# One stage of a hybrid decoder step: small operands turned on TensorE and channels in two halves in the RG-LRU

### Which function is being tuned?

```python
def _rglru(u_raw, gate, conv_buf, h0, W, l):
    B, L, _ = u_raw.shape
    cw = W['lru_conv_w'][l]
    xp = jnp.concatenate([conv_buf.astype(u_raw.dtype), u_raw], axis=1)
    u = W['lru_conv_b'][l] + xp[:, 0:L] * cw[0]
    for j in range(1, LRU_CONV):
        u = u + xp[:, j:j + L] * cw[j]
    ub = u.reshape(B, L, LRU_BLOCKS, LRU_WIDTH // LRU_BLOCKS)
    r = jax.nn.sigmoid(jnp.einsum('blnc,ncd->blnd', ub, W['lru_wa'][l]).reshape(B, L, LRU_WIDTH) + W['lru_ba'][l])
    i = jax.nn.sigmoid(jnp.einsum('blnc,ncd->blnd', ub, W['lru_wx'][l]).reshape(B, L, LRU_WIDTH) + W['lru_bx'][l])
    log_a = -LRU_C * r.astype(F32) * jax.nn.softplus(-W['lru_lambda'][l].astype(F32))
    a = jnp.exp(log_a)
    b = jnp.sqrt(-jnp.expm1(2.0 * log_a)) * (i * u).astype(F32)
    b = b.at[:, 0].add(a[:, 0] * h0.astype(F32))
    _, h = lax.associative_scan(_lin_comb, (a, b), axis=1)
    y = h.astype(u_raw.dtype) * jax.nn.gelu(gate)
    return y, xp[:, L:], h[:, -1]
```

### What was edited?

The 36 rows of the small operands come in seven DMAs as rows of 256 channels, issued from ACT's queue; PE transposes them into columns in PSUM, and DVE copies them to SBUF. The new states go the opposite way: DVE gathers 36 columns, PE transposes them, ACT copies them out of PSUM and issues four DMAs. The block-diagonal weights are loaded from ACT's queue instead of SP's. Each half has its own semaphores: the convolution waits for its own half's loads, and the gates, the two activations behind them, the products, the square root, the scan, the output product and the store follow half by half. The square of `gate` and the square of `a` are done on ACT, the second as an Exp with twice the rate into a tile of its own. The sample part of each half is issued ahead of the prompt part. The removed lines are those of the function printed above.

```diff
...
 def stage_lru(nc, I, O, S, K):
...
     NCOL = 416
...
+    NP_ = T // NCOL
+    R_H0, R_CW, R_VEC, NROWS = 3 * NB, 4 * NB, 4 * NB + 4, 4 * NB + 8
+    F_S, F_H, F_HS, NFIN = 3, 3 + 3 * NB, 4 + 3 * NB, 4 + 4 * NB
     with Room(nc, "lru") as r:
...
+        xp, xs = r.sb("xp", [P, 2, 3 + L]), r.sb("xs", [P, 2, NB, 3 + NT])
+        gate, u, a, a2, inp, th, h = (r.sb(n, [P, 2, T]) for n in ("gate", "u", "a", "a2", "inp", "th", "h"))
         wa = r.sb("wa", [P, 2, 2, P])
...
+        rows, cols = r.sb("rows", [NROWS, GW]), r.sb("cols", [P, 2, NROWS])
+        rate = {n: r.sb("rate_" + n, [P, 2]) for n in ("abs", "exp", "ln", "floor", "sum", "log", "neg", "twice")}
+        carry = r.sb("carry", [P, 2, NB])
+        fin, frow = r.sb("fin", [P, 2, NFIN]), r.sb("frow", [NFIN, GW])
+        p_g, p_t, p_f = r.ps("p_g", [P, 4, 512]), r.ps("p_t", [P, 512]), r.ps("p_f", [P, 512])
...
         @block.sync
         def _(sp):
+            for c in range(2):
+                f = slice(R_UX + c * P, R_UX + (c + 1) * P)
+                sp.dma_start(xs[:, c, :, 3:], S["feat"][f, L:T].rearrange("p (b t) -> p b t", t=NT)).then_inc(xs_loaded[c], 16)
+                sp.dma_start(xp[:, c, 3:3 + L], S["feat"][f, 0:L]).then_inc(x_loaded[c], 16)
+            for c in range(2):
+                sp.dma_start(gate[:, c, :], S["feat"][R_UG + c * P:R_UG + (c + 1) * P, :]).then_inc(g_loaded[c], 16)
+            for c in range(2):
+                sp.wait_ge(y_done, c + 1)
+                sp.dma_start(S["group"][G_LRU + c * P:G_LRU + (c + 1) * P, :], th[:, c, :]).then_inc(stored, 16)
+            sp.wait_ge(stored, 16 * 6)
...
+        @block.tensor
+        def _(pe):
+            pe.wait_ge(rows_loaded, 16 * 7)
+            for c in range(2):
+                last = nc.tensor.transpose(p_t[:, c * P:c * P + NROWS], rows[:, c * P:(c + 1) * P], K["ident"][0:NROWS, 0:NROWS])
+            last.then_inc(turned, 1)
+            pe.wait_ge(w_loaded, 128)
             n = 0
             for c in range(2):
...
+                pe.wait_ge(mixed, c + 1)
+                for k in range(NP_):
                     for g in range(2):
                         if n >= 4:
                             pe.wait_ge(gate_out, n - 3)
                         nc.tensor.matmul(p_g[:, n % 4, 0:NCOL], wa[:, g, c, :], u[:, c, k * NCOL:(k + 1) * NCOL],
                                          start=True, stop=True).then_inc(gated, 1)
                         n += 1
+            pe.wait_ge(fin_ready, 2)
+            for c in range(2):
+                last = nc.tensor.transpose(p_f[0:NFIN, c * P:(c + 1) * P], fin[:, c, :], K["ident"][:])
+            last.then_inc(fin_turned, 1)
...
         @block.scalar
         def _(act):
             s = nc.scalar
             step = Steps(act, as_)
...
+            nc.scalar.preload_act_table_set(LN_EXP)
+            at = 0
+            for name, n in (("state_lru_conv", 3 * NB), ("state_lru_h", NB), ("lru_conv_w", 4)):
+                src = I[name].rearrange("b j w -> (b j) w") if name == "state_lru_conv" else I[name]
+                act.dma_start(rows[at:at + n, :], src).then_inc(rows_loaded, 16)
+                at += n
+            for name in ("lru_conv_b", "lru_ba", "lru_bx", "lru_lambda"):
+                act.dma_start(rows[at:at + 1, :], I[name].unsqueeze(0)).then_inc(rows_loaded, 16)
+                at += 1
...
+            act.wait_ge(zeroed, 1)
+            for g, name in enumerate(("lru_wa", "lru_wx")):
+                for k in range(4):
+                    half = HD * (k % 2)
+                    act.dma_start(wa[half:half + HD, g, k // 2, half:half + HD], I[name][k]).then_inc(w_loaded, 16)
+            act.wait_ge(lam_ready, 1)
+            step(s.activation(rate["exp"][:], rate["abs"][:], ACT.Exp, scale=-1.0))
+            s.activation(rate["ln"][:], rate["exp"][:], ACT.Ln, bias=1.0).then_inc(ln_done, 1)
+            for c in range(2):
+                act.wait_ge(g_loaded[c], 16)
+                s.activation(h[:, c, :], gate[:, c, :], ACT.Square, scale=0.044715 ** 0.5).then_inc(squared, 1)
             n = 0
             for c in range(2):
...
+                for k in range(NP_):
+                    for dst, v in ((a, 1), (inp, 2)):
                         act.wait_ge(gated, n + 1)
                         s.activation(dst[:, c, k * NCOL:(k + 1) * NCOL], p_g[:, n % 4, 0:NCOL], ACT.Sigmoid,
...
+                                     bias=cols[:, c, R_VEC + v:R_VEC + v + 1]).then_inc(gate_out, 1)
                         n += 1
...
+                act.wait_ge(gate_out, n)
+                act.wait_ge(rates, 1)
+                s.activation(th[:, c, :], a[:, c, :], ACT.Tanh, scale=rate["neg"][:, c:c + 1]).then_inc(tanh_done, 1)
+                act.wait_ge(cubed, c + 1)
+                s.activation(h[:, c, :], h[:, c, :], ACT.Sigmoid, scale=1.5957691216057308).then_inc(sig_done, 1)
+            act.wait_ge(tanh_done, 2)
             for c in range(2):
...
+                step(s.activation(a2[:, c, :], a[:, c, :], ACT.Exp, scale=rate["twice"][:, c:c + 1]))
+                s.activation(a[:, c, :], a[:, c, :], ACT.Exp, scale=rate["log"][:, c:c + 1]).then_inc(exp_done, 1)
             for c in range(2):
...
+                act.wait_ge(prod_done, c + 1)
+                s.activation(th[:, c, :], th[:, c, :], ACT.Sqrt).then_inc(root_done, 1)
+            act.wait_ge(fin_turned, 1)
+            step(s.activation(frow[:], p_f[0:NFIN, 0:GW], ACT.Copy))
+            act.dma_start(O["lru_conv_p"], frow[0:F_S, :]).then_inc(stored, 16)
+            act.dma_start(O["lru_conv_s"].rearrange("b j w -> (b j) w"), frow[F_S:F_H, :]).then_inc(stored, 16)
+            act.dma_start(O["lru_h_p"].unsqueeze(0), frow[F_H:F_HS, :]).then_inc(stored, 16)
+            act.dma_start(O["lru_h_s"], frow[F_HS:NFIN, :]).then_inc(stored, 16)
...
         @block.vector
         def _(dve):
             v = nc.vector
             step = Steps(dve, vs)
             v.memset(wa[:], 0.0).then_inc(zeroed, 1)
...
+            v.memset(xp[:, :, 0:3], 0.0)
+            dve.wait_ge(turned, 1)
+            step(v.tensor_copy(cols[:], p_t[:, 0:2 * P].rearrange("p (c n) -> p c n", c=2)[:, :, 0:NROWS]))
+            lam = cols[:, :, R_VEC + 3]
+            v.scalar_tensor_tensor(out=rate["abs"][:], in0=lam, scalar=-1.0, in1=lam, op0=ALU.mult,
+                                   op1=ALU.max).then_inc(lam_ready, 1)
+            v.tensor_scalar(rate["floor"][:], lam, -1.0, 0.0, ALU.mult, ALU.max)
+            for c in range(2):
+                step(v.tensor_copy(xs[:, c, :, 0:3], cols[:, c, 0:R_H0].rearrange("p (b j) -> p b j", j=3)))
             for c in range(2):
                 us = u[:, c, L:T].rearrange("p (b t) -> p b t", t=NT)
+                dve.wait_ge(xs_loaded[c], 16)
+                dve.wait_ge(x_loaded[c], 16)
                 for j in range(4):
...
+                    w = cols[:, c, R_CW + j:R_CW + j + 1]
                     if j == 0:
...
+                        bias = cols[:, c, R_VEC:R_VEC + 1]
+                        v.tensor_scalar(us, xs[:, c, :, 0:NT], w, bias, ALU.mult, ALU.add)
+                        step(v.tensor_scalar(u[:, c, 0:L], xp[:, c, 0:L], w, bias, ALU.mult, ALU.add))
                     else:
...
+                        v.scalar_tensor_tensor(out=us, in0=xs[:, c, :, j:j + NT], scalar=w, in1=us, op0=ALU.mult, op1=ALU.add)
+                        step(v.scalar_tensor_tensor(out=u[:, c, 0:L], in0=xp[:, c, j:j + L], scalar=w, in1=u[:, c, 0:L],
                                                     op0=ALU.mult, op1=ALU.add))
...
+                dve.sem_inc(mixed, 1)
+                if c == 0:
+                    dve.wait_ge(ln_done, 1)
+                    step(v.tensor_tensor(rate["sum"][:], rate["floor"][:], rate["ln"][:], ALU.add))
+                    v.tensor_scalar(rate["log"][:], rate["sum"][:], -8.0, None, ALU.mult)
+                    v.tensor_scalar(rate["twice"][:], rate["sum"][:], -16.0, None, ALU.mult)
+                    v.tensor_scalar(rate["neg"][:], rate["sum"][:], 8.0, None, ALU.mult).then_inc(rates, 1)
+                v.tensor_copy(fin[:, c, 0:F_S], xp[:, c, L:L + 3])
+                v.tensor_copy(fin[:, c, F_S:F_H].rearrange("p (b j) -> p b j", j=3), xs[:, c, :, NT:NT + 3])
             for c in range(2):
+                dve.wait_ge(squared, c + 1)
+                v.scalar_tensor_tensor(out=h[:, c, :], in0=h[:, c, :], scalar=1.0, in1=gate[:, c, :], op0=ALU.add,
+                                       op1=ALU.mult).then_inc(cubed, 1)
+            for c in range(2):
+                dve.wait_ge(gate_out, 2 * NP_ * (c + 1))
+                step(v.tensor_tensor(inp[:, c, :], inp[:, c, :], u[:, c, :], ALU.mult))
+                dve.wait_ge(sig_done, c + 1)
+                step(v.tensor_tensor(gate[:, c, :], gate[:, c, :], h[:, c, :], ALU.mult))
+            for c in range(2):
+                dve.wait_ge(exp_done, c + 1)
+                dve.wait_ge(tanh_done, c + 1)
```

(106 more changed lines are left out.)

### Where does the old version spend its time?

The page is one execution under the profiler, slowest core; times in us unless marked ns, Lnnn a source line. Parts: engine busy times, 40 slices in busy tenths (PEclk is TensorE's granted clock), DMA queues, the critical chain, the costliest instruction groups (busy, mean ns, idle before and its releaser), DMA issues. The chain is left out here.

```text
span 5002.8 us, 54879 instructions
## 1 busy us (share of the span) xinstructions
PE 3983.9 (80%) x18587; PEld 2898.5 (58%) x18587; DVE 2016.0 (40%) x3049; ACT 1427.9 (29%) x2333; POOL 643.2 (13%) x1000
## 2 busy tenths in 40 slices
PE   8999866999956514398645997555999999999997
PEld 6778634555635402295522443333878878888876
DVE  3031157777657652303221322334344344344333
ACT  3131133444445320000001222223234243243233
POOL 1010003545630003202001010011000000000000
PEclk9999958999976757655557997767999999999999
DMA  4233213111110145424125320145233333333222
GB/s 145 80 120 101 76 32 81 41 28 39 31 55 26 42 9 114 121 68 130 42 61 160 101 87 31 47 142 173 93 106 133 99 105 131 103 121 101 76 77 77
DMA packets 322278, 425.77 MB, mean 85 GB/s; under 512 B 101200, under 2 KB 222836, under 8 KB 320580
## 3 DMA queue, kind: packets, MB, share of 16 engines
q1 hardware_dynamic: 250632, 287.48, 19.6%
q0 software_dynamic: 36928, 117.14, 7.5%
q10 hardware_dynamic: 34496, 18.24, 1.3%
HBM read 340.35 MB, written 84.76 MB: 85 GB/s over the span
## 5 line engine op out<-in xcount | busy, mean ns | idle before, releaser
L2960 PE MATMUL ff_p<-ff_h,ff_wl 128*128 128x512 f32 x1024 | 402.9, 393 | 24.5 <-DVE ff_wl L3168 17.4
L3168 DVE TENSOR_TENSOR ff_wl<-ff_w_raw,ff_w 128x2048 fp32r<-128x2048 f32 x128 | 293.5, 2293 | 309.8 <-ACT ff_w L3056 308.9
L3021 PE MATMUL ff_p<-ff_w,ff_yl 128*128 128x512 f32 x1024 | 404.0, 395 | 11.5 <-DVE ff_yl L3178 9.9
L3021 PE MATMUL ff_p<-ff_wl,ff_yh 128*128 128x512 f32 x1024 | 400.8, 391 | 0.0
L2960 PE MATMUL ff_p<-ff_hl,ff_w 128*128 128x512 f32 x1024 | 400.6, 391 | 0.0
L2960 PE MATMUL ff_p<-ff_h,ff_w 128*128 128x512 f32 x1024 | 400.4, 391 | 0.0
L3021 PE MATMUL ff_p<-ff_w,ff_yh 128*128 128x512 f32 x1024 | 400.3, 391 | 0.0
L1490 ACT ACTIVATE att_e<-att_p 128x512 f32<-128x512 f32 (+3 forms) x432 | 205.7, 509 | 309.2 <-PE att_p L1378 307.0
L3056 ACT ACTIVATE ff_w<-ff_w_raw 128x2048 fp32r<-128x2048 f32 x128 | 244.7, 1911 | 150.4 <-PE ff_p L3021 113.2
L1542 DVE TENSOR_REDUCE att_mx<-att_p 128x1 f32<-128x512 f32 (+3 forms) x432 | 229.9, 572 | 85.0 <-PE att_p L1409 60.4
L3178 DVE TENSOR_TENSOR ff_yl<-ff_y,ff_yh 128x512 fp32r<-128x512 f32 x256 | 171.3, 689 | 199.9 <-ACT ff_yh L3070 199.9
(11 more groups left out here) (713 smaller groups left out, 7529.0 us busy)
## 6 DMA issues: line engine op xcount, KB each, us to landing
ff_w_raw<-in_w_ff SPq DMA_DIRECT2D x128, 1024.0 KB, 5.3
att_raw<-scratch_feat SPq DMA_DIRECT2D x72, 256.0 KB, 4.1
scratch_feat<-proj_f SPq DMA_DIRECT2D x68, 256.0 KB, 2.0
proj_w_raw<-in_w_in POOLq DMA_DIRECT2D x24, 512.0 KB, 4.1
smp_fox_vb<-in_cache_fox_kv ACTq DMA_DIRECT2D x96, 128.0 KB, 2.5
proj_w_raw<-in_w_in POOLq DMA_DIRECT2D x40, 256.0 KB, 3.9
proj_x<-in_x_prompt POOLq DMA_DIRECT2D x16, 512.0 KB, 4.3
smp_fox_kb<-in_cache_fox_kv SPq DMA_DIRECT2D x64, 128.0 KB, 2.4
```

The lines of the kernel that those rows point to most:

```text
L2960: last = mm(p[:, bank, :], lhs(a, c), b[:, c, :], start=(c == 0 and a is wl), stop=(c == KC - 1 and a is w and b is h))
L3021: last = mm(bank, a[:, v % NY, cols], b[:, U % 2, o:o + 512], start=(q == 0 and s == 0 and a is yl), stop=(q == UB - 1 and s == 3 and a is ...
L3168: v_.tensor_tensor(wl[:, U % 2, :], w_raw[:, U % 2, :], w[:, U % 2, :].bitcast(F32), ALU.subtract).then_inc(w_lo, 1)
```

### How long did it take before?

| what | before |
|---|---|
| time, median of 3 runs | 5004.77 us (5001.44 to 5007.13) |
| profiled execution, its own time | 5004.3 us |
| profiled execution, span | 5002.8 us |
| mean granted clock of PE | 0.845 |
| PE busy in the span | 3983.9 us (80%) |
| DVE busy in the span | 2016.0 us (40%) |
| ACT busy in the span | 1427.9 us (29%) |
| packets of DMA in the span | 322278, of these under 512 B 101200 |
| packets of DMA in 1725 to 1905 us | 25189, of these under 512 B 24001 |

### What was expected?

The prediction took the stage between two barriers as DMA-bound at both ends, with DVE and ACT taking turns between; 163.5 - 84 = 79.5 us go, so 5004.8 - 79.5 = 4925 us, range 4913 to 4938.

### Faster or slower?

Change in run time: -1.6%.

The median is 4924.6 us (4922.6 to 4928.0, four runs) against 5003.1 us before (4997.9 to 5007.1, four runs): a ratio of 0.9844, 95% interval 0.9827 to 0.9861, 78.5 us less.

What follows compares the result with a forecast made beforehand.

Steps and rivals of the forecast that it cites:

- What is saved in the stage comes off the span in full: Stage alone between two barriers, 163.5 us: savings inside shorten the span in full, since nothing of the next stage starts earlier.
- Two ends of the stage are DMA, the tail behind stores in four-byte pieces: Stage's ends before the change: DVE idle 23.5 us for small operands; no engine computes for 52.6 us after the last product.
- The convolution starts at about 10.5 us after the stage's start, in place of DVE's release at 24.1: Stage's start: seven row loads, a transpose and a copy let the convolution start at about 10.5 us instead of 24.1.
- ACT sets the pace of the middle, last Exp near 55 us, last product near 78 us: Stage's middle: ACT's gates, activations and table load put last Exp near 55 us; DVE's products and scans end near 78.
- The last store lands 5 us later: Stage's end: the last store of 1 MB, with nothing queued ahead, lands about 5 us after the last product.
- The stage takes 84 us: Whole stage after the change: about 84 us in place of 163.5, so 79.5 us go.
- The way to the other side, a lower clock: PE's mean granted clock falls from 0.845 to 0.820, time about 5045 us; slower by over 0.2% given chance 0.015.

### Why was the prediction right?

The forecast was 4925 us, and 4924.6 were measured, against 5003.1 before. The main cause is that the stage no longer ends on stores in pieces of four bytes: with the outputs alone sent as rows turned on TensorE, the kernel took 4963.8 us against 5006.1, and the tail of the stage, from the end of the last scan to the next stage, fell from 57.3 to 12.0 us. The other parts are smaller: the inputs alone as rows gave 4999.2 us, the halves and squares alone 4989.0 us.

- *What is saved in the stage comes off the span in full.* It holds within the scatter of the rest: the stage shrank by 83.1 us, the profiled span by 78.6. The rest of the kernel is the same program in all eight profiles and took 4839.2 us (before) to 4846.0 us, 4843.8 in the changed one (span less stage); the profile before is the lowest of them. Nothing was given back by a mechanism that a run shows.
- *Two ends of the stage are DMA, the tail behind stores in four-byte pieces.* Shown. With as many stores but half of their pieces the tail was 39.9 us in place of 57.3; with the same pieces in 12 stores instead of 22 it was 49.3; as rows 12.0. So the pieces and the number of stores both count; their shares aren't separated. Per channel 36 new values went out, 36 x 256 = 9216 pieces, and 40 came in, 10240. Together that is 19456, close to the 20139 packets under 512 B that the profile lost. The Trainium skill, "DMA: Bandwidth & Descriptors", Rules for kernel authors, says that an access pattern with a strided last dimension becomes one descriptor an element; the count of packets agrees.
- *The convolution starts at about 10.5 us after the stage's start, in place of DVE's release at 24.1.* It started at 8.2. The forecast put this down to the rows alone. With the inputs alone as rows it started at 16.3 us, behind a wait for the load of `gate`; the rest comes from the wait for each load by itself.
- *ACT sets the pace of the middle, last Exp near 55 us, last product near 78 us.* Measured 52.8 (1788.26 - 1735.51) and 76.1 us (1811.63 - 1735.51). The terms that the forecast names don't add up to its marks: 10.5 and 9.5 us to the first matmul, 13 of gates, 16 of activations and a table load of 1.3 make 50.3, not 55, and from there four half products and two scans make 17.8 us up to the last product, not 23. From the first matmul to the last Exp the stage took 35.2 us, of which ACT was busy for 29.0 and waited 5.3 for matmuls; from there to the last product it took 23.4, with one more half product of 2.3 us, a wait of 0.9 for a square root and some small instructions besides the named terms. So the 5 us that each mark holds without a name were a margin; that they fit is luck as far as the forecast goes.
- *The last store lands 5 us later.* Measured 4.3 us.
- *The stage takes 84 us.* It took 80.4, mostly because the convolution started 2.3 us earlier than forecast; and 4.3 us followed on the last product, where the marks of 78 and 84 leave 6. That the total fits to half a microsecond is in part chance: 3.6 us more were saved in the stage than forecast, and the rest of the profiled execution was 4.6 us longer than in the profile before, which is inside its scatter.
- *The way to the other side, a lower clock.* The mean granted clock went from 0.845 to 0.850; it didn't happen.

### What carries over to other kernels?

Where a stage ends on a barrier, look at the stretch between its last busy engine and the next stage's first instruction: here it was 53 us of 163, and storing 36 values a channel as rows took 45 us off. Gather such values, turn them on the matrix engine and store rows; count pieces and DMAs, not bytes. Give each load its own semaphore once the slow small ones are gone: it was worth 8 us here, and no run had it with the small ones in place. Overlap halves where two engines take turns (about 16 us here); which of the two did the squares mattered little (2 us).

### What did the runs show of the hardware?

- The time that a DMA's issue holds SP's queue follows neither its pieces nor its bytes. A load of 1024 pieces of four bytes took 0.49 us, one of 384 pieces 0.49 to 2.17 us, a store of 128 pieces 0.36 us ahead of the others and 3.72 us behind them, all in the kernel before. A load of 1 MB in long rows took 0.33 us there, and 4.40 us in the kernel with the inputs alone as rows:

```profile
1741.27 4.40 SPq L2131 DMA_DIRECT2D lru_gate<-scratch_feat  x1
```

  What was already on its way seems to decide it; no run tests that.
- Loads in four-byte pieces were cheaper than stores. DMAs of 384 pieces each landed 4.1 us after their issue as loads and 17.2 us as stores (kernel before; KB each, median us to landing):

```profile
lru_xs<-in_state_lru_conv SPq DMA_DIRECT2D x16, 1.5 KB, 4.1
out_lru_conv_s<-lru_xs SPq DMA_DIRECT2D x16, 1.5 KB, 17.2
```

  10240 pieces in cost the head 8.4 us as long as it waited for all large loads too, and at most the 16.5 us by which it shrank in all; 9216 out cost the tail 45 us.
- Beside the loads of 1 MB the weights of 16 KB landed 6.2 to 9.1 us after their issue from ACT's queue (median 8.0), against 2.0 us before, from SP's queue and behind those loads. It cost nothing: the matmuls waited for the convolution until 1753.1.
- PE's clock fell back after a gap between the halves. Stretches of the kernel after (start and end, length in us, busy us and instructions of PE, PEld, DVE, ACT, POOL, then the granted clock as a share of full speed, the DMA share and GB/s):

```profile
1758.70:1766.00 7.30, 7.26 (x21) 3.53 (x19) 7.12 (x7) 6.46 (x9) 0.00 (x0) 1.00 0.00 0
1766.00:1768.20 2.20, 0.01 (x1) 0.01 (x1) 2.20 (x2) 2.20 (x3) 0.00 (x0) 1.00 0.00 0
1768.20:1772.40 4.20, 4.20 (x7) 2.15 (x8) 4.00 (x2) 2.93 (x6) 0.00 (x0) 0.59 0.00 0
```

PE was busy at 2.4 GHz up to 1766.0 (a granted clock of 1.00), waited 2.2 us for ACT to free a buffer, and then ran mostly at 1.2 GHz until 1772.4 (0.59 on average). The matmuls of this stage were 19.0 us busy in place of 17.0.

- A switch of ACT's tables between two large activations cost its load and no more here. Timeline of the kernel after:

```profile
1776.96 1.92 ACT L2195 ACTIVATE lru_h<-lru_h 128x2080 f32<-128x2080 f32 x1
1778.89 1.28 ACT L2198 ACT_TABLE_LOAD   x1
...
1780.19 2.03 ACT L2198 ACTIVATE lru_a<-lru_a,lru_rate_twice 128x2080 f32<-128x2080 f32 x1
```

From the end of one activation (1776.96 + 1.92 = 1778.88) to the start of the next, at 1780.19, it is 1.31 us, of which the load is 1.28. The Trainium skill, "ScalarE: Activation LUTs", What ACT_TABLE_LOAD costs, states 1283 ns for the load, which agrees, and a drain of 1380 ns on top, which this trace doesn't show.
